# The last eight down slabs as transfers of their own, the last in two column parts, and half the last variance on GpSimd

### What is the reference?

```python
def layer_norm(x, g, b):
    mu = jnp.mean(xf, axis=-1, keepdims=True)
    var = jnp.mean(jnp.square(xf - mu), axis=-1, keepdims=True)
    y = (xf - mu) * lax.rsqrt(var + LN_EPS)
    return (y * g.astype(jnp.float32) + b.astype(jnp.float32)).astype(x.dtype)
...
def swiglu_ffn(x, w_gate, w_up, w_down):
    h = jax.nn.silu(jnp.einsum('bsd,df->bsf', x, w_gate)) * jnp.einsum('bsd,df->bsf', x, w_up)
    return jnp.einsum('bsf,fd->bsd', h, w_down)
...
        mix = hybrid_mixer(h, w_in[l], b_forget[l], attn_sinks[l], w_o_fox[l], w_o_swa[l], w_out[l])
        h = layer_norm(DEEPNORM_ALPHA * h + mix, ln1_g[l], ln1_b[l])
        ff = swiglu_ffn(h, w_gate[l], w_up[l], w_down[l])
        h = layer_norm(DEEPNORM_ALPHA * h + ff, ln2_g[l], ln2_b[l])
```

### What was edited?

Slabs DN 14 to 21, the last four loads, come as one transfer for each slab. The second slab of each load has a semaphore of its own. The last slab, DN 21, comes in two transfers of 512 columns each; the host lays its columns out so that each part holds 256 columns of either half. Its two matmuls of 512 columns become four of 256, two behind each part. In the second LayerNorm GpSimd computes -0.5 * (variance + eps), which VectorE computed before. The core of the diff:

```diff
--- before.py
+++ after.py
@@ -92,6 +92,8 @@
 AT = {name: n for n, name in enumerate(USES)}
 assert sorted(sum(LOADS, [])) == sorted(USES)
 N_SLABS = len(USES)
+
+APART = len(LOADS) - 4
 
 
 def is_narrow(load):
@@ -228,7 +230,7 @@
         wf_landed = sem("wf_landed")
         kv_landed = [sem(f"kv_landed{c}") for c in range(KC + 1)]
         slab_landed = [sem(f"slab_landed{b}") for b in range(BUFFERS + MORE_BUFFERS)]
-        last_landed = sem("last_landed")
+        second_landed = [sem(f"second_landed{l}") for l in range(len(LOADS) - APART + 1)]
         params_landed = sem("params_landed")
         keys_landed = sem("keys_landed")
         rows_landed = sem("rows_landed")
@@ -290,6 +292,7 @@
         ln_moments = sem("ln_moments")
         ln_var = sem("ln_var")
         ln_root = sem("ln_root")
+        ln_half = sem("ln_half")
         ln_done = sem("ln_done")
         turned = sem("turned")
         normed = sem("normed")
@@ -314,8 +317,8 @@
 
         def landed(engine, name):
             load, h = PLACE[name]
-            if load == len(LOADS) - 1 and h == 1:
-                engine.wait_ge(last_landed, 16)
+            if load >= APART and h == 1:
+                engine.wait_ge(second_landed[load - APART], 16)
             else:
                 b, _, uses = BUFFER_OF[load]
                 engine.wait_ge(slab_landed[b], 16 * (uses + 1))
@@ -357,11 +360,14 @@
                     sp.dma_start(raw[b][:, 0:2 * FF_WIDTHS[2]], narrow[k]).then_inc(slab_landed[b], 16)
                 else:
                     k = sum(not is_narrow(m) and m[0][0] != "KV" for m in LOADS[:l])
-                    if l < len(LOADS) - 1:
+                    if l < APART:
                         sp.dma_start(raw[b][:, :], slabs[k]).then_inc(slab_landed[b], 16)
                     else:
+
                         sp.dma_start(raw[b][:, 0:SLAB], slabs[k][:, 0:SLAB]).then_inc(slab_landed[b], 16)
-                        sp.dma_start(raw[b][:, SLAB:2 * SLAB], slabs[k][:, SLAB:2 * SLAB]).then_inc(last_landed, 16)
+                        for side in range(2 if l == len(LOADS) - 1 else 1):
+                            cols = slice(SLAB + side * PIECE, SLAB + (side + 1) * PIECE if l == len(LOADS) - 1 else 2 * SLAB)
+                            sp.dma_start(raw[b][:, cols], slabs[k][:, cols]).then_inc(second_landed[l - APART + side], 16)
 
             def load_x(c, n):
                 group = c if c < 2 else 1 + c // 2
@@ -449,6 +455,9 @@
             pool.tensor_tensor(fg_c, fg_c, fg_inv, ALU.mult).then_inc(fg_pool, 1)
             pool.wait_ge(fg_pool, 6)
             pool.tensor_tensor(fg_az, fg_az, fg_c, ALU.subtract).then_inc(fg_pool, 1)
+
+            pool.wait_ge(ln_var, 2)
+            pool.tensor_scalar(rstd[:, 4:5], mv[:, 1:2], LN_EPS, -0.5, ALU.add, ALU.mult).then_inc(ln_half, 1)
 
         @block.scalar
         def _(act):
@@ -761,7 +770,8 @@
                 dve.tensor_tensor(mrg[:, cols], gof[:, cols], gos[:, cols], ALU.add).then_inc(merged, 1)
 
             mean, v = mv[:, 0:1], mv[:, 1:2]
-            r, y, half_v, root = (rstd[:, q:q + 1] for q in range(4))
+            r, y, half_0, root, half_1 = (rstd[:, q:q + 1] for q in range(5))
+            half_v = half_0, half_1
 
             def statistics(k):
 
@@ -774,10 +784,13 @@
 
             def inverse_root(k):
                 dve.wait_ge(ln_var, k + 1)
-                half = step(dve.tensor_scalar(half_v, v, LN_EPS, -0.5, ALU.add, ALU.mult))
+                if k == 0:
+                    step(dve.tensor_scalar(half_v[0], v, LN_EPS, -0.5, ALU.add, ALU.mult))
+                else:
+                    dve.wait_ge(ln_half, 1)
                 dve.wait_ge(ln_root, k + 1)
-                dve.wait_ge(dve_step, max(half, step(dve.reciprocal(r, root))))
-                dve.wait_ge(dve_step, step(dve.tensor_scalar(y, r, half_v, r, ALU.mult, ALU.mult)))
+                dve.wait_ge(dve_step, step(dve.reciprocal(r, root)))
+                dve.wait_ge(dve_step, step(dve.tensor_scalar(y, r, half_v[k], r, ALU.mult, ALU.mult)))
                 dve.wait_ge(dve_step, step(dve.tensor_scalar(y, y, 1.5, r, ALU.add, ALU.mult)))
 
             statistics(0)
@@ -1105,7 +1118,18 @@
                 landed(pe, name)
                 if q == 0:
                     pe.wait_ge(hid_kept, b + 1)
-                finished(pair(MIX_BANK[1], hidT[:, b % 2, i, h * TOK:(h + 1) * TOK], name, False, s == 21), name)
+                lhs = hidT[:, b % 2, i, h * TOK:(h + 1) * TOK]
+                if s < 21:
+                    finished(pair(MIX_BANK[1], lhs, name, False, False), name)
+                else:
+
+                    for side in range(2):
+                        if side:
+                            pe.wait_ge(second_landed[-1], 16)
+                        for t, half in enumerate((top, bottom)):
+                            src = loaded(name)[:, side * PIECE + t * 256:side * PIECE + (t + 1) * 256]
+                            last = mm(ps[half, MIX_BANK[1], side * 256:(side + 1) * 256], lhs, src, False, True)
+                    finished(last, name)
 
             first_chunk()
             products(1, range(7))
@@ -1255,7 +1279,8 @@
             b = min(s // 8, 2)
             i, h = down_chunks(b)[s - 8 * b]
             row = FF_FIRST[b] + h * FF_WIDTHS[b] // 2 + i * P
-            return w_down[row:row + P]
+            rows = w_down[row:row + P]
+            return rows.reshape(P, 2, 2, 256).transpose(0, 2, 1, 3) if s == 21 else rows
         c = CHUNKS[s] if kind == "W" else s
         return by_kind[kind][c * P:(c + 1) * P]
```

### What does the profiler show before the change?

The page is one execution under the profiler, slowest core; times in us unless marked ns, Lnnn a source line. Parts: engine busy times, 40 slices in busy tenths (PEclk is TensorE's granted clock), DMA queues, the critical chain, the costliest instruction groups (busy, mean ns, idle before and its releaser), DMA issues.

```text
span 204.0 us, 2227 instructions; the slowest of 8 cores (201.7 to 204.0 us)
## 1 busy us (share of the span) xinstructions
PE 180.1 (88%) x862; PEld 92.2 (45%) x862; DVE 53.1 (26%) x125; ACT 54.8 (27%) x115; POOL 18.8 (9%) x30
## 2 busy tenths in 40 slices
PE   0399799999999999999999899999999999674770
PEld 0378478888863642454564433343333334121120
DVE  0476032280090442644321304300100100100014
ACT  2585169150130122543463101710110103000010
POOL 7700129800000000000000000000000000000000
PEclk9999999999999999999999999999999999999997
DMA  5999999999999999999999999999999999999601
GB/s 67 317 324 330 326 336 344 350 334 349 331 347 328 339 318 350 339 315 361 336 344 334 342 345 353 317 358 345 339 328 326 321 343 330 356 345 336 206 11 51
DMA packets 11250, 63.60 MB, mean 312 GB/s; under 512 B 1348, under 2 KB 1732, under 8 KB 5224
## 3 DMA queue, kind: packets, MB, share of 16 engines
q1 hardware_dynamic: 11240, 63.46, 92.8%
HBM read 63.20 MB, written 0.26 MB: 311 GB/s over the span
## 4 chain that ended last, share of the span: by engine, by line
PE 74%; DMA 19%; DVE 4%; ACT 1%; issue 1%; DVEq 0%; SPq 0%
PE ps L825 70%; DMA raw<-in_slabs 16%; DMA raw<-in_kv 3%; PE ps L974 1%; DVE stats L769 1%; PE ps L1097 1%; PE ps L977 1%; PE ps L1030 0%; PE ps L1054 0%; DVE t_sb L813 0%; DVE fg L649 0%; ACT hi L456 0%; ACT fg L456 0%; PE ps L927 0%; DVE rstd L780 0%
## 5 line engine op out<-in xcount | busy, mean ns | idle before, releaser
L825 PE MATMUL ps<-raw,hT 128*64 128x512 f32 (+1 forms) x192 | 38.9, 559 | 0.3 <-DMA raw<-in_narrow 0.3
L825 PE MATMUL ps<-raw,xw 128*64 128x512 f32 (+2 forms) x144 | 29.4, 509 | 0.0
L825 PE MATMUL ps<-x_parts,hi 128*128 128x512 f32 x64 | 21.0, 421 | 8.3 <-ACT hi L456 8.3
L825 PE MATMUL ps<-raw,hidT 128*64 128x512 f32 x88 | 20.8, 601 | 6.8 <-DMA raw<-in_slabs 6.8
L825 PEld LDWEIGHTS ps<-raw,hT 128*64 128x64 f32 x192 | 13.4, 137 | 24.0 <-issue 22.4
L825 PE MATMUL ps<-hi,x_parts 128*128 128x512 f32 x64 | 20.5, 410 | 1.5 <-DVE fg L649 1.5
L825 PEld LDWEIGHTS ps<-x_parts,hi 128*128 128x128 f32 x64 | 13.0, 205 | 11.0 <-issue 8.2
L825 PEld LDWEIGHTS ps<-raw,xw 128*64 128x64 f32 (+1 forms) x144 | 10.2, 142 | 10.9 <-issue 10.6
L825 PEld LDWEIGHTS ps<-hi,x_parts 128*128 128x128 f32 x64 | 12.8, 201 | 4.7 <-DVE fg L649 1.9
L825 PEld LDWEIGHTS ps<-raw,hidT 128*64 128x64 f32 x88 | 5.6, 136 | 20.2 <-DMA raw<-in_slabs 12.7
L803 DVE TENSOR_TENSOR hidden<-silu,ps 128x512 f32<-128x512 f32 (+1 forms) x3 | 1.9, 642 | 46.2 <-PE ps L825 46.2
(11 more groups left out here) (151 smaller groups left out, 172.7 us busy)
## 6 DMA issues: line engine op xcount, KB each, us to landing
raw<-in_slabs SPq DMA_DIRECT2D x47, 1024.0 KB, 22.4
raw<-in_narrow SPq DMA_DIRECT2D x8, 768.0 KB, 24.1
raw<-in_kv SPq DMA_DIRECT2D x7, 512.0 KB, 12.8
x_area<-in_xT SPq DMA_DIRECT2D x3, 512.0 KB, 9.3
raw<-in_slabs SPq DMA_DIRECT2D x2, 512.0 KB, 28.4
x_area<-in_xT SPq DMA_DIRECT2D x2, 256.0 KB, 6.2
raw<-in_kv SPq DMA_DIRECT2D x2, 256.0 KB, 6.4
out<-y_sb SPq DMA_DIRECT2D x2, 128.0 KB, 1.8
```

Of the source, the lines that this page charges most:

```text
L825: return pe.matmul(dst, lhs, rhs, start=start, stop=stop, skip_group_check=True)
```

### What were the times without the change?

| | |
|---|---|
| time, median of 3 runs | 204.99 us (204.39 to 205.1) |
| the profiled execution's own time | 205.75 us |
| its span on the slowest core (core 1) | 204.0 us |
| spans of all 8 cores | 201.7 to 204.0 us |
| PE busy | 180.1 us (88%) |
| VectorE busy | 53.1 us (26%) |
| ScalarE busy | 54.8 us (27%) |
| GpSimd busy | 18.8 us (9%) |
| read from HBM | 63.20 MB |
| chain that ended last | PE 74%, DMA 19%, VectorE 4%, ScalarE 1% |
| 1 MB slab transfers, issue to landing | 22.4 us |
| the two 512 KB slab transfers, issue to landing | 28.4 us |

### What was predicted before the run?

The prediction took PE waiting for weight transfers, then the last slabs' matmuls, to bound the end: 0.7 us saved plus 0.07 makes 0.77, less 0.2 for transfers and smaller rows, net 0.6 us; 204.4 us, between 203.7 and 205.2.

### What happened to the run time?

The kernel now needs 1.2% more time.

The changed kernel takes 208.06 us (median), the kernel before, measured beside it, 204.94 us. The ratio is 1.012, with a 95% interval of 1.008 to 1.016: 1.2% slower. Ratios here leave disturbed executions out and medians do not; on the chip of the last two experiments most executions were disturbed, so their medians, around 220 us, say nothing.

The account below looks back on a forecast made before the run.

Parts of the forecast that it names:

- PE waits for weights there, and four slabs of arithmetic lie behind the last wait: Kernel end, slowest core: slab transfers hold the chain until 193.87 us, then 16 matmuls (four slabs) take 3.68 us.
- Single completions bring the end down by 0.7 us: End of the down projection: slabs 18 to 21 start as each lands, so matmuls end at 196.9, not 197.60 us.
- The half variance on GpSimd saves 0.07 us and is in time: Vector tail: moving it saves 0.07 us of its 0.15; GpSimd has from 199.2 to 200.24 us for it.
- Four more transfers and smaller rows cost 0.2 us: Last slab loads: four more transfers and rows of 4 and 2 KB, formerly 8 and 4, cost an estimated 0.2 us.
- The strongest way to the other side: Last 224 KB of one DMA engine come 10% later, 0.9 us: end near 205.2, or 206.1 if doubled; slower by over 0.5%: 0.08.
- the late engine: One of 16 DMA engines, read from some 27 GB/s after 193.7 us, sends slabs 19 to 21 until about 195.95 us.

Follow-up runs that it names:

- the last two experiments: Changed kernel with last eight slabs contiguous and a few added matmuls: ratio 0.997; kernel before with its last two slabs contiguous: no ratio, profiled execution 206.3 us.

### Why was the prediction wrong?

The prediction was 204.4 us, 0.3% faster, and at most 205.2; measured were 208.06 us beside 204.94, a ratio of 1.012.

**The main cause.** The cut transfers read 4 KB out of every 8 KB in HBM, since two slabs lie with their rows alternating. On the slowest core such transfers ran at 251 and 221 GB/s in two stretches of 4 us where the kernel before had 344 and 280, with the DMA engines at least as busy in the second (0.97 against 0.87) and nearly so in the first (1.00 against 1.03). With the same transfers from slabs that each lie contiguous, the stretches were at 333 and 281 GB/s and the ratio fell from 1.012 to 0.998 (0.996 to 1.0001). With the column-wise cut of six slabs alone, and nothing else of the change, the ratio was 1.0116. Why the alternating rows are slow, and why the dip comes in stretches with 351 GB/s between them, stays open.

**How it reached the end.** By two ways, late bytes and the TensorE clock, and on the slowest core of the changed kernel more by the clock. There the last three slabs took 4.50 us, most of it at 1.2 GHz; at the 0.92 us a slab of before they would have taken 2.8. An estimate: the last part landed at 198.0 us and half a slab at full clock takes 0.46 us, so the down projection could have ended at 198.4 or 198.5 us; it ended at 199.96. Some 1.5 us are the clock and 0.9 us the late transfers, against an end at 197.60 before; that makes the 2.4 us by which it ended later. In the run with the column-wise cut alone the two ways stood side by side. Two cores had their last slab as early as the slowest core of before and lost 1.70 us by the clock (16 matmuls in 5.35 us, in 3.65 us on a core at 2.4 GHz). The slowest core of that run had the full clock from 192 us on, but its last slab landed at 198.4 us and not at 196.4.

**Step by step.**

- "PE waits for weights there, and four slabs of arithmetic lie behind the last wait." Right: 3.68 us behind 193.87 us.
- "Single completions bring the end down by 0.7 us." The mechanism is there, a little smaller. The landings that it worked out for the last two slabs, 195.07 and 196.27 us, are in the trace of before 195.2 and 196.4. From the last landing to the last matmul passed 1.2 us before, and with the change 0.7 us where the clock was full (on one core of the changed kernel, and on seven when its slabs lay contiguous): 0.5 us gained. With contiguous slabs the kernel was 0.2% faster, about 0.4 us, an interval that just touches no change.
- "The half variance on GpSimd saves 0.07 us and is in time." Right: 0.06 us, and GpSimd was done 0.5 us early.
- "Four more transfers and smaller rows cost 0.2 us." This is the step that failed. No row stood behind it. On the slowest core the last bytes landed 1.6 us later than before (198.0 against 196.4), almost eight times that. And the cause was named wrongly: not number or row size, for both are the same in the run with contiguous slabs, which lost nothing, but which addresses a transfer touches.
- What was left out: that TensorE can fall to half clock while it waits more. In the kernel before its clock read 1.00 on every core to the last matmul, on the slowest with waits of at most 1.69 us in the down projection (one core had one of 2.29), so no row of before gave a warning; but the sum took 0.92 us a slab for granted while it changed the rhythm of the waits. This was the larger half, about 1.5 us.
- The strongest way to the other side, all last bytes 10 or 20% later (0.9 or 1.8 us), gave 205.2 and 206.1 us. The 1.6 us of later landing lie between the two; the time came out higher because the clock was left out.

A row of before gave a hint of the first part. The last pair was already read in that alternating manner, and from 188.6 us on the rate was mostly 246 to 300 GB/s against 340 in the 4 us before, while the engines were still at 1.06 of their time between 188 and 190 us. I read the end of that row, for the late engine, and not its beginning. It was no more than a hint: with the last pair contiguous the kernel before moved 283 to 306 GB/s between 188 and 192 us, where it had 262 to 289, and its last slab landed no earlier.

The Trainium skill, "DMA: Bandwidth & Descriptors", section "Latency and other measured facts", tells of slower copies at large power-of-two row pitches in HBM (from 512 KB up), and infers aliasing of HBM channels. This case shows a loss at a pitch of 8 KB with rows of 4 KB, cured by a contiguous layout. Whether it is the same effect, and whether channels are the reason, was not tested here.

### What carries over to other kernels?

When a transfer is cut to get an earlier completion, lay its piece out contiguous in HBM too, and first look whether some transfer of that shape already runs in the trace: its rate is a first hint of the price. And where TensorE waits for weights, a sum needs a second case with the clock down: four slabs that took 3.65 us took 5.35 here, and on eight cores the unluckiest one sets the time.

### What did the runs show that was not expected?

- Transfers to 64 of the 128 partitions were slow even though they were contiguous in HBM with rows of 8 KB: with three loads cut so, the cores moved 200 to 239 GB/s between 180 and 185 us, against 326 to 352 before, all the while with busy DMA engines, and the kernel took 3.6% longer. Their number is not the reason: the changed kernel with contiguous slabs has more transfers and lost nothing. The Trainium skill, "SBUF — State Buffer", section "Door 1: The DMA port swizzle", says that partitions 0 to 63 reach only 8 of the 16 ports of the memory, and so do 64 to 127. By its 436 GB/s for all ports that would be 218 as an estimate; the trace agrees roughly, with 200 to 239 GB/s in that stretch and 231 to 243 in the next 5 us.
- In one execution of one kernel, under the same code, cores differ by 1.70 us in the same 16 matmuls (3.65 and 5.35 us), because one kept its clock and the other didn't. Waits of 2.31 and 2.66 us stood before the full clock, waits of 2.13 and 2.55 us before the half one.
- Added matmuls keep the clock up, and are paid as soon as TensorE is no longer waiting: three short ones behind each slab made a slab cost 1.76 us instead of 0.92.
